# Sample attention: page numbers read one stage ahead, separate waits for pages and local keys, all copies of turned probabilities on ScalarE

## The edit

The page numbers of the first pair are read into registers at the end of the stage ahead, by both issuing engines. Pages 0 to 3, pages 4 to 7 and the window have semaphores of their own, and TensorE waits for each just before the matmuls that read it. The queries are scaled and laid out by VectorE in four operations, where ScalarE scaled them and GpSimd laid them out. The four groups of transposed probabilities are all copied by ScalarE.

```diff
# prompt stage, end of the SyncE and of the GpSimd program
+                sample.read_numbers(sp, 0)
...
+                sample.read_numbers(pool, 1)
# class SampleInputs
+    def number(self, queue, b, j):
+        at = b * PAGES + j
+        return queue.value_load(self.table[0:1, at:at + 1], min_val=0, max_val=self.n_pool - 1)
+
+    def read_numbers(self, queue, b):
+
+        queue.wait_ge(self.table_landed, 16)
+        self.first_numbers[b] = [self.number(queue, b, j) for j in range(PAGES)]
# sample stage, load
-            done = past_landed[b2][bt]
             for j in range(PAGES):
-                page = queue.value_load(table[0:1, b * PAGES + j:b * PAGES + j + 1], min_val=0, max_val=n_pool - 1)
+                page = given.number(queue, b, j) if bt else given.first_numbers[b][j]
+                done = (past_landed if j < PAGES // 2 else rest_landed)[b2][bt]
                 queue.dma_start(past[bt][:, b2, j, :], slc_pages[bass.ds(page, 1)].rearrange("o p c -> (o p) c")
                                 ).then_inc(done, 16)
-            queue.dma_start(win[bt][:, b2, :], win_kv[b]).then_inc(done, 16)
+            queue.dma_start(win[bt][:, b2, :], win_kv[b]).then_inc(win_landed[b2][bt], 16)
# sync, gpsimd
-                sp.wait_ge(table_landed, 16)
...
-                pool.wait_ge(q_ready, 1)
-                for r in range(GROUP_HEADS):
-                    pool.tensor_copy(q[:, :, r * DEC_SEQ:(r + 1) * DEC_SEQ],
-                                     q_in[:, r, :].rearrange("p (b t) -> p b t", t=DEC_SEQ)).then_inc(q_ready, 1)
-                pool.wait_ge(table_landed, 16)
# scalar
-                act.wait_ge(landed, 16 * 8)
-                act.activation(q_in[:], q_in[:], ACT.Copy, scale=SCALE).then_inc(q_ready, 1)
...
-                    for n in range(0, 4, 2):
+                    for n in range(4):
                         act.wait_ge(t_ready, 4 * bt + n + 1)
                         if bt:
                             act.wait_ge(pv_ready, bt)
-                        act.activation(probt[:, 4 * n:4 * n + 4, :].rearrange("p a c -> p (a c)"), t_ps[:, 0, :],
-                                       ACT.Copy).then_inc(pt_act, 1)
+                        if n < 3:
+                            act.activation(probt[:, 4 * n:4 * n + 4, :].rearrange("p a c -> p (a c)"),
+                                           t_ps[:, n % 2, :], ACT.Copy).then_inc(pt_act, 1)
+                        else:
+                            act.activation(probt[:NEW, 12:14, :].rearrange("p a c -> p (a c)"),
+                                           t_ps[:NEW, 1, 0:2 * P], ACT.Copy)
+                            act.activation(probt[:N_CMP, 14, :], t_ps[:N_CMP, 1, 2 * P:3 * P], ACT.Copy
+                                           ).then_inc(pt_act, 1)
# tensor
                 def scores(bt):
-                    for b2 in range(2):
-                        pe.wait_ge(past_landed[b2][bt], 16 * (PAGES + 1))
                     if bt:
                         pe.wait_ge(p_ready, bt)
-                    for half in range(2):
+                    for half, arrived in enumerate((past_landed, rest_landed)):
+                        for b2 in range(2):
+                            pe.wait_ge(arrived[b2][bt], 16 * (PAGES // 2))
...
+                    for b2 in range(2):
+                        pe.wait_ge(win_landed[b2][bt], 16)
...
                     for n in range(4):
-                        if n >= 2 or bt:
-                            if n % 2 == 0:
-                                pe.wait_ge(pt_act, 2 * bt + n // 2)
-                            else:
-                                pe.wait_ge(pt_dve, 2 * bt + n // 2)
+                        if n >= 2:
+                            pe.wait_ge(pt_act, 4 * bt + n - 1)
+                        elif bt:
+                            pe.wait_ge(pt_act, 4 * bt)
...
-                    pe.wait_ge(pt_act, 2 * bt + 2)
-                    pe.wait_ge(pt_dve, 2 * bt + 2)
+                    pe.wait_ge(pt_act, 4 * bt + 4)
# vector
+                dve.wait_ge(landed, 16 * 8)
+                for r in range(GROUP_HEADS):
+                    dve.tensor_scalar(q[:, :, r * DEC_SEQ:(r + 1) * DEC_SEQ],
+                                      q_in[:, r, :].rearrange("p (b t) -> p b t", t=DEC_SEQ), SCALE, None, ALU.mult
+                                      ).then_inc(q_ready, 1)
...
-                    for n in range(1, 4, 2):
-                        dve.wait_ge(t_ready, 4 * bt + n + 1)
-                        if bt:
-                            dve.wait_ge(pv_ready, bt)
-                        if n == 1:
-                            dve.tensor_copy(probt[:, 4:8, :].rearrange("p a c -> p (a c)"), t_ps[:, 1, :]
-                                            ).then_inc(pt_dve, 1)
-                        else:
-                            dve.tensor_copy(probt[:NEW, 12:14, :].rearrange("p a c -> p (a c)"),
-                                            t_ps[:NEW, 1, 0:2 * P])
-                            dve.tensor_copy(probt[:N_CMP, 14, :], t_ps[:N_CMP, 1, 2 * P:3 * P]).then_inc(pt_dve, 1)
                     if bt + 1 < PAIRS:
                         maxima(bt + 1)
```

More of the change, by code:

```diff
@@ L2881, with __init__ @@
 class SampleInputs:
-    def __init__(self, core, ctx, nat, proj, rows_dram, rules, page_table, gates_dram):
+    def __init__(self, core, ctx, nat, proj, rows_dram, rules, page_table, gates_dram, n_pool):
+        self.n_pool, self.first_numbers = n_pool, {}
         self.core, self.nat, self.proj, self.rows_dram = core, nat, proj, rows_dram
@@ L2975, in sample_nsa_stage @@
         past_landed = [[core.sem(f"past_landed_{b2}_{s}") for s in range(PAIRS)] for b2 in range(2)]
+        rest_landed, win_landed = ([[core.sem(f"{name}_{b2}_{s}") for s in range(PAIRS)] for b2 in range(2)]
+                                   for name in ("late_pages_landed", "pair_windows_landed"))
         c_ready, cmax, pc_ready, crec_ready, pcn_ready, pct_ps, pct_ready, imp_ps, imp_ready, impg_ps = map(
@@ L3080, in _ @@
                 every = [(b2, g) for b2 in range(2) for g in range(KV_GROUPS)]
-                pe.wait_ge(q_ready, 1 + GROUP_HEADS)
+                pe.wait_ge(q_ready, GROUP_HEADS)
                 pe.wait_ge(landed, 16 * 8)
@@ L4029, in x_back @@
                 sp.wait_ge(win_copied, 16 * DEC_BATCH)
-            sample = SampleInputs(core, c1, nat, o["proj"], rows, i["rules"], i["page_table"], gates_dram)
+            sample = SampleInputs(core, c1, nat, o["proj"], rows, i["rules"], i["page_table"], gates_dram, n_pool)
             prompt_nsa_stage(core, nat, kc, vc, o["proj"], rows, o_t, *(t[:].rearrange("p k t -> p (k t)") for t in (x, x_r)),
```

## The computation

```python
def nsa_sample(qh, kv_c, kv_s, kv_w, gates, cmp_params, rel_bias, pool_c, pool_s, win_buf, page_table):
    ...
    kc = compress(full_c[:, :, 0], pe_k, w1_k, w2_k)
    vc = compress(full_c[:, :, 1], pe_v, w1_v, w2_v)
    n_slc = -(-total // SLC_BLOCK)
    past_s = pool_s[page_table].reshape(bsz, PAST_LEN, 2, NSA_KV_HEADS, HEAD_DIM)
    ...
    win = jnp.concatenate([win_buf, kv_w], axis=1)
    ...
    o = nsa_core(qh, q_pos, kc, vc, ks_blk, vs_blk, win[:, :, 0], win[:, :, 1], kw_pos, gates, rel_bias)

def nsa_core(q, q_pos, kc, vc, ks_blk, vs_blk, kw, vw, kw_pos, gates, rel_bias):
    ...
    logit_c = jnp.einsum('bqgrd,bkgd->bgrqk', q, kc) * scale + rel_bias_2d(rel_bias, dist_c)
    p_c = masked_softmax(logit_c, dist_c >= 0, axis=-1)
    imp = jnp.einsum('bgrqk,ks->bgqs', p_c, overlap)
    _, idx = lax.top_k(imp, min(SLC_TOPN, n_slc))
    ...
    p_s = masked_softmax(logit_s.reshape(bsz, G, tq, kk, NSA_GROUP), ...)
    p_w = masked_softmax(logit_w, mask_w, axis=-1)
    return gates[..., 0:1] * o_cmp + gates[..., 1:2] * o_slc + gates[..., 2:3] * o_win
```

## The kernel as it stood

| | us |
|---|---|
| median of 3 runs | 2794.3 (2794.01 to 2796.8) |
| profiled execution, its time | 2791.72 |
| its span | 2790.1 |
| mean granted clock of TensorE | 0.952 of full speed |

### One profiled run, no edit

The page is one execution under the profiler, slowest core; times in us unless marked ns, Lnnn a source line. Parts: engine busy times, 40 slices in busy tenths (PEclk is TensorE's granted clock), DMA queues, the critical chain, the costliest instruction groups (busy, mean ns, idle before and its releaser), DMA issues. The chain is left out here.

```text
span 2790.1 us, 45798 instructions
## 1 busy us (share of the span) xinstructions
PE 2572.4 (92%) x18190; PEld 2427.7 (87%) x18190; DVE 1624.1 (58%) x2911; ACT 1021.6 (37%) x2117; POOL 255.7 (9%) x301
## 2 busy tenths in 40 slices
PE   6999999999989998898699996797779999999998
PEld 6999999999979998888566774796679999999997
DVE  7766666644353321764477763765586666666434
ACT  6333333421134322431466661444443333332112
POOL 0000000000112331111200004130100000000002
PEclk9999999999989999998599998898889999999999
DMA  3222222522026556131300005303012222242221
GB/s 100 80 82 73 74 78 82 189 92 78 1 105 126 97 129 176 48 110 41 98 24 24 9 1 198 124 12 109 31 46 72 74 78 82 70 149 101 78 78 65
DMA packets 132918, 229.05 MB, mean 82 GB/s; under 512 B 27474, under 2 KB 83330, under 8 KB 130914
## 3 DMA queue, kind: packets, MB, share of 16 engines
q1 hardware_dynamic: 108290, 200.46, 22.2%
q0 software_dynamic: 20384, 15.53, 2.2%
q10 hardware_dynamic: 4032, 10.12, 1.1%
HBM read 179.19 MB, written 56.63 MB: 85 GB/s over the span
## 5 line engine op out<-in xcount | busy, mean ns | idle before, releaser
L710 PE MATMUL ffn_gate_up<-ffn_h_hi,ffn_w 128*128 128x272 f32 x1912 | 560.2, 293 | 47.2 <-DVE ffn_w L869 33.9
L712 PE MATMUL ffn_gate_up<-ffn_h_hi,ffn_w 128*128 128x272 f32 x1912 | 557.1, 291 | 0.0
L711 PE MATMUL ffn_gate_up<-ffn_h_lo,ffn_w 128*128 128x272 f32 x1912 | 554.4, 290 | 0.0
L710 PEld LDWEIGHTS ffn_gate_up<-ffn_h_hi,ffn_w 128*128 128x128 f32 x1912 | 363.4, 190 | 51.3 <-DVE ffn_h_lo L864 20.3
L711 PEld LDWEIGHTS ffn_gate_up<-ffn_h_lo,ffn_w 128*128 128x128 f32 x1912 | 364.4, 191 | 0.0
L712 PEld LDWEIGHTS ffn_gate_up<-ffn_h_hi,ffn_w 128*128 128x128 f32 x1912 | 363.7, 190 | 0.0
L1072 DVE SCALAR_TENSOR_TENSOR x<-ffn_down,x 128x364 f32<-128x364 f32 (+1 forms) x240 | 125.9, 534 | 300.1 <-PE ffn_down L260 300.1
L869 DVE TENSOR_TENSOR ffn_w<-ffn_w_raw,ffn_w 128x512 fp32r<-128x512 f32 x264 | 181.1, 687 | 96.9 <-ACT ffn_w L564 96.7
L564 ACT ACTIVATE ffn_w<-ffn_w_raw 128x512 fp32r<-128x512 f32 x264 | 159.9, 624 | 90.6 <-PE ffn_down L712 76.7
L258 PE MATMUL mix_ps<-h_mix_hi,mix_w_hi 128*128 128x364 f32 x480 | 162.6, 339 | 16.5 <-DVE h_mix_lo L140 12.5
L710 PE MATMUL ffn_down<-ffn_h_hi,ffn_w 128*128 128x272 f32 x552 | 163.1, 295 | 7.4 <-DVE ffn_w L869 5.9
(11 more groups left out here) (557 smaller groups left out, 6650.2 us busy)
## 6 DMA issues: line engine op xcount, KB each, us to landing
ffn_w_raw<-in_w_ffn_in SPq DMA_DIRECT2D x88, 512.0 KB, 3.8
scratch_ffn_act<-ffn_prod SPq DMA_DIRECT2D x88, 272.0 KB, 2.5
ffn_h_raw<-scratch_ffn_act SPq DMA_DIRECT2D x44, 544.0 KB, 7.7
mix_w_lo<-in_w_mix SPq DMA_DIRECT2D x20, 512.0 KB, 5.7
ffn_h_raw<-in_w_ffn_out SPq DMA_DIRECT2D x16, 512.0 KB, 9.1
scratch_pages<-in_cmp_pages POOLq DMA_DIRECT2D x64, 128.0 KB, 8.2
cmp_raw_pages<-scratch_pages SPq DMA_DIRECT2D x8, 1024.0 KB, 4.8
ffn_w_sum<-in_w_ffn_out SPq DMA_DIRECT2D x14, 512.0 KB, 10.9
```

Of the source, the lines that this page charges most:

```text
L710: pe.matmul(out, hi, x_hi, start=start, stop=False, skip_group_check=chained)
L711: pe.matmul(out, hi, x_lo, start=False, stop=False, skip_group_check=chained)
L712: mm = pe.matmul(out, lo, x_hi, start=False, stop=stop, skip_group_check=chained)
```

## Expected

The sample attention's chain through TensorE, VectorE and ScalarE was taken as the bound, its savings passing wholly to the kernel. 5.0 + 0.6 + 3.0 + 2.9 + 3.5 = 15 us, less 0.5, gave 2779.8 us, range 2776.5 to 2784.5.

## Measured

Run time went down by 0.56%.

The changed kernel takes 2775.86 us (median of 6 runs, 2773.91 to 2780.02); the kernel before, on the same chips, 2793.87 us. The ratio is 0.9944, 95% interval 0.9931 to 0.9956, so 15.6 us of 2793.87 (12.3 to 19.3). Run once more beside the experiments it gave 0.9942 (0.9928 to 0.9957), 16.2 us. It is faster, by 0.6%. Applied to the 2794.3 us of before that the forecast started from, the first ratio gives 2778.7 us; the plain median lies 0.6 us under the low end of the forecast's range, 2776.5.

What follows compares the result with a forecast made beforehand.

Steps and rivals of the forecast that it cites:

- The opening: Sample attention, before the first scores: TensorE's 5.03 us idle wait for the first pair's last window goes, saving 5.0 us.
- scaling on VectorE: Query preparation: without ScalarE's step and GpSimd's 0.77 us, everything starts about 0.6 us sooner.
- Four copies in a row on ScalarE: Copies of transposed probabilities: ScalarE alone ends about 0.3 us later than the two engines did.
- The two turns: From weighted sums to the next scores: TensorE no longer waits 1.9 us for exponentials, saving 1.5 us in each turn.
- The wait before the last mean: Before the fourth pair: TensorE's wait of 3.58 us shrinks to about 0.6, saving 2.9 us.
- The last pair: After that wait: with the gap gone the clock should stay up; transposes and weighted sums save about 3.5 us.
- the 0.5 us taken off for late pages: Deduction of 0.5 us from the 15 us sum, for pages that come later than reckoned.
- The way to no gain that was named: Earlier loads crowd, first windows land no sooner, ScalarE delays exponentials as much as VectorE gains: 2794 us; within 0.2%, chance 0.04.

## Looking back

### Why the prediction was right, and where it missed

The forecast was 2779.8 us, a gain of 14.5 us; the ratio says 15.6 us (12.3 to 19.3), and the stage is 14.66 us shorter in the trace. The main cause of the measured outcome is that VectorE no longer copies turned probabilities: with that part alone the kernel gained 9.5 us (ratio 0.9966, interval 0.9954 to 0.9978), and with the copies put back into the changed kernel the ratio rose from 0.9944 to 0.9989. The second cause is the earlier start of the first scores: with the copies shared as before and the rest of the change kept, TensorE's steps from the second pair's scores to the last pair's weighted sums started 6.4 to 6.6 us sooner than in the kernel before, and timed beside the kernel with the copies alone (9.5 us) the whole change gained 16.2. In the trace the 14.66 us are 6.57 up to the second pair's scores and 8.09 after them.

**The opening was said to give 5.0 us of waiting and 0.6 us by scaling on VectorE; it gave 6.45.** The first scores start 11.20 us after the last eviction of the stage ahead, not 17.65. The wait of 5.03 us for the window went wholly. The queries were ready 0.7 us sooner: in every kernel with the scaling on VectorE the compressed branch starts 1.25 or 1.26 us after that eviction, in every other 1.97. Not foreseen, the compressed branch also ran 0.6 us faster, since the clock stayed at 2.4 GHz for its first matmuls (2.5 us, against 3.1 with a fall inside). Why it stayed is open: with one wait for all loads TensorE had waited the same 1.3 us for its queries, and there the clock fell inside them and 0.5 us of this was gone. In the traces the early numbers and the separate waits are both needed: with the numbers read in the stage TensorE waited 2.13 us for pages, and with one wait for everything 2.50 us for the last window. Loads that start together also slow each other: the median page of the opening loads (before: 1680 to 1692 us, after: 1680 to 1687) landed 4.1 us after its issue on SyncE's queue, where it had been 2.8, and 4.5 instead of 2.9 on GpSimd's; the DMA engines were 0.74 to 1.02 busy where they had been 0.54 to 0.80. The Trainium skill, page "DMA: Bandwidth & Descriptors", section "Issuing engines are not separate DMA queues", says that issuing from several engines saves the issue time only, as all share 16 engines. Two engines issue in both kernels here, so no run shows what a further one would do; the trace agrees on the sharing: with 16 pages issued in 5.16 us instead of 9.65, each took longer to land.

**Four copies in a row on ScalarE were said to end 0.3 us later than two on each engine; they ended no later.** From the start of the first pair's transposes to its weighted sums it is 3.06 us, before 3.14. Two copies of 128x512 took ScalarE 1.09 us together, and 64x256 took it 0.36 us where VectorE needed 0.42.

**The two turns were said to save 1.5 us each; they saved 2.0 and 0.8, and the second was then lost.** VectorE's maxima start before the copies and the waits for the exponentials (1.89 and 1.70 us) are gone. But in the second turn the clock fell to 1.2 GHz during the second pair's weighted sums, which took 5.03 us instead of 3.98, and the fourth pair's scores behind them took 7.63 us instead of 5.60.

**The wait before the last mean was said to shrink by 2.9 us; it shrank by 3.3,** from 3.58 to 0.29.

**The last pair was said to keep the full clock once that wait was gone, worth 3.5 us.** From the mean to the last copy it took 8.84 us instead of 12.78, so 3.9 us. That waiting was the cause in the kernel before is shown by filling it: with 24 matmuls that nothing reads in the wait and nothing else changed, this part took 8.15 us and the clock stayed up. The step that failed is the general one behind it, that the clock stays up where there is no gap. It fell at 1728 and at 1752 us of the changed kernel, with TensorE busy for 2.00 of the 2 us around each fall and no wait above 0.8 us in the pair's turn. With only the copies moved it fell in the third pair's weighted sums, and that kernel's last mean ran at half clock (1.58 us) with no wait before it. The first fall in the changed kernel cost 1.05 + 2.03 = 3.1 us. That the sum came out all the same is luck: by the trace the two turns gave 0.8 us with the fall in them where 3.0 was said, while the opening, the wait before the last mean and the last pair gave 1.9 us more than said and the 0.5 us taken off for late pages weren't lost. Added up: 6.57 + 2.01 + 0.80 - 2.03 + 3.37 + 3.94 = 14.66. (3.37 is the wait's shrinking and 0.08 of copies.)

The Trainium skill, page "TensorE: Matmul & The Clock Gate", section "HAM oscillation — how this bites in real kernels", describes an engine that drops to 1.2 GHz because it waits for data between short bursts. The last pair of the kernel before, where the wait was for ScalarE, and its filled form agree with it; the two falls in the changed kernel, during unbroken weighted sums, aren't of that kind.

**The way to no gain that was named, that the earlier loads crowd each other until the first windows land no sooner and ScalarE delays the exponentials, did not come.** The crowding is there: the first two windows landed at about 1692.2 and 1694.2 us, the second later than the 1692 reckoned. But TensorE asked for them only at 1695.26, and the second pair's exponentials begin 0.6 us after the first pair's copies end.

Two things stay open. With the page numbers read in the stage (ratio 0.9938) or with one wait (0.9925) the kernel wasn't measurably slower than with the whole change, although the trace shows the waits of 2.13 and 2.50 us. For the first its trace has a reason: the clock didn't fall in the second pair's weighted sums, and the stage took 74.43 us, the changed kernel's 74.41. For the second it has none, as its stage took 81.00 us. So it isn't shown that the early numbers or the separate waits, each by itself, shorten the kernel's time; the waits that they remove are shown. And with the copies shared again the timed gain was 3 us (-0.8 to 7) where the trace promised 6.5. Executions of one kernel differ by 5 to 18 us, with mean clocks between 0.949 and 0.959, so parts of 2 to 4 us were not resolved by the times.

### What to carry to other kernels

Where two engines share a chore and one of them also has the next step of the chain, give the whole chore to the other, if it would wait anyway: here ScalarE could do nothing before VectorE's maxima, so its extra copies were free. Split a wait only together with an earlier issue, and shorten the issue by taking register reads out of it, ahead of the barrier; in the traces here either part alone left a wait of 2.1 to 2.5 us, though the times didn't resolve it. Close a wait of TensorE and look at the clock as well as at the wait: it may pay back more than the wait (filling one of 3.6 us gave 4.6 us behind it here), or fall elsewhere and take back what another part had won.

### What the runs showed of the hardware

- The granted clock fell from 2.4 to 1.2 GHz without a wait: in both executions of the changed kernel during the second pair's weighted sums (busy 2.00 of 2.00 us). With the numbers read in the stage the same work started 4.1 us later and it did not fall; with one wait for all loads the work started 6.3 us later and it fell again. What decides it stays open. So a gain of a few us in such a stage can vanish by where the fall comes.
- A VectorE operation on two SBUF inputs of 128x2 values, usually 0.16 us, was held while GpSimd computed. In the changed kernel two of them took 0.50 and 0.78 us and ended at 1717.51 and 1718.53, when GpSimd's operations begun before them were over (1717.49 and 1718.51). The Trainium skill, page "SBUF — State Buffer", section "🔬 SBUF: two separate sides", says that the two engines take a shared pair of ports by exclusive lock, a VectorE operation with two SBUF inputs being one that needs it. The trace agrees. With the page numbers read in the stage one took 1.20 us, from 1720.28 to 1721.48: it began inside the first of two GpSimd multiplications in a row (1719.90 to 1721.45) and was held over both.
- With only the copies moved such an operation took 2.05 us and ended at 1711.83, right after two GpSimd multiplications in a row (1710.26 to 1711.81). It had begun 0.48 us before them, while GpSimd issued a load, so why it wasn't done by then isn't shown; in the changed kernel one ran in 0.16 us beside such an issue, at 1704.50. The held operation left 0.97 us of the wait for the third pair's scores in place.
- Reading a page number into a register right before a load costs the issuing engine as much as the load's issue: GpSimd issued a load every 1.14 us with it, and eight in 4.67 us without.
